# Gated GLA outputs of heads 0 to 2: transposed by DMAs from SyncE's queue, norm weight applied in place

## The edit

For heads 0 to 2, SyncE issues one transposing DMA per tile, from `v_s` to `ogT`, as soon as VectorE has scaled that tile. The issues stand behind the store of the head's final state and ahead of the next head's sample state loads. ScalarE waits for the DMA of a tile before it overwrites that tile. TensorE's transposes and VectorE's ten evictions of these heads go; VectorE instead multiplies the four 128x1184 blocks of `ogT` by the norm weight in place, after its second scan of the `values` stage and after all ten DMAs. The output projection waits for the last of these passes. Head 3 stays as it was. Some semaphores share a name (`ring0` to `ring9`) with other, earlier or later, loads.

```diff
@@ -268,7 +268,7 @@
         HS = [(i, 32 if i == 8 else 128) for i in range(9)]
         PCHUNKS = [(0, 512), (512, 384)]
         PTILES = [(0, 1, 2, 3), (4, 5, 6)]
-        XF = {("p", t): f"xf{t}" for t in range(7)} | {("m", n): f"xf{n % 2}" for n in range(10)}
+        XF = {("p", t): f"xf{t}" if t < 2 else f"ring{t - 2}" for t in range(7)} | {("m", n): f"xf{n % 2}" for n in range(10)}
         CHUNKS = [(0, 384), (384, 384), (768, 416)]
         CTILES = [(0, 1, 2), (3, 4, 5), (6, 7, 8, 9)]
 
@@ -481,9 +481,6 @@
                     if i < 2:
                         for c in range(3):
                             LG(h, i, c)
-                    if h:
-                        for t in ((0, 1), (2, 3), (4, 5), (6, 7), (8, 9))[i] if i < 5 else ():
-                            RT(h - 1, t)
 
             def KN(h, c):
                 b = pick("tr", "kn", h, c)
@@ -633,7 +630,7 @@
                 transposes(b, pv, lambda g: kdup[ki][:T, g].rearrange("p a b -> p (a b)"), 4, T, "ktr", *key)
                 freed[b] = ("kT" + side(key[1]), *key)
 
-            e.wait_ge(*at("ogT", 2, 9))
+            e.wait_ge(*at("gon", 2, 3))
             for blk in range(4):
                 wt = wtile("oa", blk)
                 e.wait_ge(*at(f"w{WN['oa', blk] % 2}", "oa", blk))
@@ -855,7 +852,7 @@
                 def V(i):
                     T = slotT(i)
                     e.wait_ge(*at("pv", h, i))
-                    e.wait_ge(*(at("rtr", h - 1, i) if h else at("ps", 3, 1)))
+                    e.wait_ge(*(at(f"ring{i}", h - 1) if h else at("ps", 3, 1)))
                     if T == 32:
                         for j in range(4):
                             ins = act(v_s[0:32, i, 128 * j:128 * j + 128], psum[BANK["v", h, i]][32 * j:32 * j + 32, 0:128], AF.Copy)
@@ -1184,16 +1181,15 @@
 
                 if h:
                     OG(h - 1)
-                    OGT(h - 1, 0)
-                    OGT(h - 1, 1)
                 scan(0)
-                if h:
-                    OGT(h - 1, 2)
-                    OGT(h - 1, 3)
                 scan(1)
                 if h:
-                    for i in range(4, 10):
-                        OGT(h - 1, i)
+                    for i in range(10):
+                        e.wait_ge(*at(f"ring{i}", h - 1))
+                    for k in range(4):
+                        kk = 4 * (h - 1) + k
+                        e.tensor_scalar(out=ogT[:, kk, :], in0=ogT[:, kk, :], scalar1=gonT[:, kk:kk + 1], scalar2=None,
+                                        op0=ALU.mult).then_inc(*done("gon", h - 1, k))
 
             def queries_keys(h):
                 def mask(c):
@@ -1593,6 +1589,10 @@
                     e.dma_start(out=vwins_o[:, 0:120, :], in_=cv[:, 8:128, :]).then_inc(*dma("kwold", 1))
                 e.wait_ge(*at("Sfin", h, 1))
                 e.dma_start(out=sfin_o[h].rearrange("(c p) e -> p c e", p=128), in_=Sf[:, h]).then_inc(*dma("sfin", h))
+                if h < 3:
+                    for i, T in MS:
+                        e.wait_ge(*at("og", h, i))
+                        e.dma_start_transpose(out=ogT[:, 4 * h:4 * h + 4, i * 128:i * 128 + T], in_=v_s[:T, i, :]).then_inc(*dma(f"ring{i}", h))
 
             e.wait_ge(*at("o", 3, 9))
             for blk in range(4):
```

More of the change, by code:

```diff
@@ L104 @@
     then_inc = wait_ge = matmul = transpose = activation = tensor_tensor = tensor_scalar = _op
-    scalar_tensor_tensor = tensor_tensor_scan = tensor_copy = memset = reciprocal = reduce_sum = dma_start = _op
+    scalar_tensor_tensor = tensor_tensor_scan = tensor_copy = memset = reciprocal = reduce_sum = dma_start = dma_start_transpose = _op
 def build_program():
@@ L1414, in PM @@
                 if s == 0:
-                    e.wait_ge(*at(f"E{g % 2}", "s", g))
+                    e.wait_ge(*at(f"ring{8 + g % 2}", "s", g))
                 for bi in range(2):
@@ L1444, in H2A @@
                 e.wait_ge(*at("ob", blk, s))
-                e.wait_ge(*at(f"hpc{m % 3}", blk, s))
+                e.wait_ge(*at(f"ring{5 + m % 3}", blk, s))
                 hp = (hpb if blk else hpa)[m % 3]
@@ L1615, in tables @@
             def tables(g):
-                e.dma_start(out=Ep[g % 2][:], in_=Ep_d[g]).then_inc(*dma(f"E{g % 2}", "p", g))
-                e.dma_start(out=Es[g % 2][:], in_=Es_d[g]).then_inc(*dma(f"E{g % 2}", "s", g))
+                e.dma_start(out=Ep[g % 2][:], in_=Ep_d[g]).then_inc(*dma(f"ring{8 + g % 2}", "p", g))
+                e.dma_start(out=Es[g % 2][:], in_=Es_d[g]).then_inc(*dma(f"ring{8 + g % 2}", "s", g))
             e.wait_ge(*at("kvf" + side(8), 8))
@@ L1645, in sync @@
                         e.wait_ge(*at("h2", *divmod(m - 3, 9)))
-                    e.dma_start(out=(hpb if blk else hpa)[m % 3][:T, :], in_=h1s[s * 128:s * 128 + T, 512 * blk:512 * (blk + 1)]).then_inc(*dma(f"hpc{m % 3}", blk, s))
+                    e.dma_start(out=(hpb if blk else hpa)[m % 3][:T, :], in_=h1s[s * 128:s * 128 + T, 512 * blk:512 * (blk + 1)]).then_inc(*dma(f"ring{5 + m % 3}", blk, s))
             e.wait_ge(*at("sfin", 3))
```

## The program it belongs to

```python
def gla_layer(h, s0, g_norm, w_in, w_gate_up, b_gate, g_onorm, w_out):
    xn = rmsnorm(h, g_norm)
    proj = xn @ w_in
    q, k, v, r, glow = jnp.split(proj, [...], axis=-1)
    logg = jax.nn.log_sigmoid((glow @ w_gate_up + b_gate).astype(jnp.float32)) / GLA_GATE_TEMP
    ...
    o, S = gla_chunked(q, k, v, logg, s0)
    o = rmsnorm(o, g_onorm.reshape(GLA_HEADS, GLA_DV))
    o = o.reshape(B, L, GLA_VALUE_DIM).astype(h.dtype) * jax.nn.silu(r)
    return h + o @ w_out, S.astype(s0.dtype)
```

## Baseline

| | before |
|---|---|
| time, median of 3 runs | 1286.34 us (1284.73 to 1306.43) |
| profiled execution: span of the slowest core (core 5) | 1284.4 us |
| spans of the 8 cores in it | 1279.7 to 1284.4 us |
| PE (TensorE) busy | 1220.4 us, 95% |
| DVE (VectorE) busy | 562.7 us, 44% |
| ACT (ScalarE) busy | 558.7 us, 43% |
| chain that ended last | PE 88%, DMA 4%, ACT 3% |

### Profiler output for the unedited kernel

How to read it: one execution, slowest core, us unless ns; L and a number is a source line. 1 busy time by engine, 2 the same in 40 slices (tenths; PEclk the granted TensorE clock), 3 DMA queues, 4 the chain that set the end, 5 groups by cost and what they waited for, 6 DMA issues and landing times.

```text
span 1284.4 us, 23701 instructions; the slowest of 8 cores (1279.7 to 1284.4 us)
## 1 busy us (share of the span) xinstructions
PE 1220.4 (95%) x8606; PEld 658.2 (51%) x8606; DVE 562.7 (44%) x947; ACT 558.7 (43%) x1143; POOL 93.6 (7%) x126
## 2 busy tenths in 40 slices
PE   2899999999999999999999999999999999999994
PEld 1565674554464455445544444456655555554442
DVE  3564442135424622561356455532245454555236
ACT  6565434145416631661453334421137364766222
POOL 0000010001000100010001111100000000000001
PEclk9999999999999999999999999999999999999997
DMA  8978684552855574485539999738644456546978
GB/s 250 192 155 148 130 110 97 66 64 85 132 67 66 142 123 62 85 169 78 64 102 190 188 183 187 140 52 132 82 56 76 58 67 93 66 75 128 152 141 276
DMA packets 110776, 151.90 MB, mean 118 GB/s; under 512 B 5448, under 2 KB 84872, under 8 KB 108440
## 3 DMA queue, kind: packets, MB, share of 16 engines
q0 software_dynamic: 84016, 88.65, 47.6%
q1 hardware_dynamic: 26360, 61.60, 17.7%
q10 hardware_dynamic: 288, 0.14, 0.0%
HBM read 193.58 MB, written 29.10 MB: 173 GB/s over the span
## 4 chain that ended last, share of the span: by engine, by line
PE 88%; DMA 4%; ACT 3%; issue 2%; DVE 1%; DVEq 0%; SPq 0%; POOL 0%; ACTq 0%; POOLq 0%
PE ps L344 28%; PE ps L702 17%; PE ps L520 9%; PE ps L647 7%; PE ps L439 3%; PE ps L407 3%; ACT arena L792 3%; PE ps L737 2%; PE ps L451 2%; DMA sb_wbuf<-w_in_a 2%; DMA arena<-xw 2%; PE ps L357 2%; PE ps L345 2%; PE ps L667 2%; PE ps L715 1%
## 5 line engine op out<-in xcount | busy, mean ns | idle before, releaser
L1116 DVE TENSOR_TENSOR arena<-ps,arena 128x512 f32<-128x512 f32 (+8 forms) x344 | 193.6, 569 | 483.1 <-PE ps L521 151.2
L344 PE MATMUL ps<-sb_wbuf,arena 128*128 128x512 bf16 (+1 forms) x1710 | 388.1, 379 | 0.0
L792 ACT ACTIVATE arena<-arena 128x512 bf16<-128x512 f32 (+9 forms) x363 | 263.8, 750 | 276.7 <-DVE arena L1116 209.2
L792 ACT ACTIVATE arena<-ps 128x512 bf16<-128x512 f32 (+9 forms) x343 | 176.4, 553 | 334.5 <-PE ps L345 105.4
L344 PEld LDWEIGHTS ps<-sb_wbuf,arena 128*128 128x128 bf16 (+1 forms) x1710 | 163.4, 98 | 199.6 <-issue 11.0
L702 PE MATMUL ps<-arena,sb_wbuf 128*128 128x384 bf16 (+1 forms) x1440 | 230.0, 313 | 0.0
L702 PEld LDWEIGHTS ps<-arena,sb_wbuf 128*128 128x128 bf16 x1440 | 138.4, 98 | 83.0 <-issue 12.0
L520 PE MATMUL ps<-arena,sb_wbuf 128*128 128x384 bf16 (+1 forms) x720 | 128.1, 330 | 0.0
L1116 DVE TENSOR_TENSOR arena<-ps,sb_gvec 128x512 bf16<-128x512 bf16 (+4 forms) x142 | 105.0, 777 | 46.8 <-PE ps L358 30.1
L1116 DVE TENSOR_TENSOR arena<-arena 128x1024 bf16<-128x1024 bf16 (+3 forms) x120 | 72.8, 613 | 62.5 <-ACT arena L792 58.5
L647 PE MATMUL ps<-sb_wbuf,arena 128*128 128x512 bf16 x432 | 99.1, 379 | 0.0
(11 more groups left out here) (114 smaller groups left out, 836.4 us busy)
## 6 DMA issues: line engine op xcount, KB each, us to landing
sb_wbuf<-w_in_a POOLq DMA_DIRECT2D x26, 1024.0 KB, 18.4
arena<-xw SPq DMA_DIRECT2D x16, 1024.0 KB, 11.2
sb_wbuf<-w_in_b POOLq DMA_DIRECT2D x16, 1024.0 KB, 15.9
arena<-xw SPq DMA_DIRECT2D x36, 256.0 KB, 8.6
sb_wbuf<-w_in_a POOLq DMA_DIRECT2D x16, 512.0 KB, 21.2
arena<-st_in SPq DMA_DIRECT2D x16, 512.0 KB, 14.2
ssamp<-arena SPq DMA_DIRECT2D x16, 512.0 KB, 3.1
sb_wbuf<-w_out_a POOLq DMA_DIRECT2D x8, 1024.0 KB, 20.7
```

The source lines that it names most:

```text
L344: e.matmul(psum[b][:T, 0:nco], lhsT=xTt[:, k, c0:c0 + T], rhs=wt[:, k, wc:wc + nco], start=k == 0, stop=False)
L792: return e.activation(out=out, in_=in_, func=func, **kw)
L1116: return e.tensor_tensor(out=out, in0=in0, in1=in1, op=op)
```

## Measured

Change in run time: +2.1%.

The changed kernel takes 1312.59 us (median of 4 runs, 1311.47 to 1314.0), 1.0212 times the kernel before, with a 95% interval of 1.0196 to 1.0229. It is slower by about 2%, and the interval leaves open whether by more or less than that; the forecast was 1281 us. All ratios compare undisturbed runs alone, while some medians, that of the kernel before among them, take in a run of the chip's slower state.

A forecast was written before the change was run, and what follows sets the result against it. The prediction took TensorE to bound the kernel where the change acts; -6.75 us of transposes plus 3 x 0.5 us of stall gave -5.2 us, hence 1281 us, range 1277 to 1318.

The forecast's parts named there:

- TensorE bounds the stage and 6.75 us of transposes leave its stream: Values stages: TensorE busy throughout; removing transposes of heads 0 to 2 saves 0.45 us x 5 x 3 = 6.75 us.
- VectorE's four weight passes for ten evictions cost nothing: VectorE, values stage: it has slack for exchanging ten evictions for four weight passes, so nothing was counted.
- The later state loads cost nothing: SyncE's queue: state loads start behind the transposes but are needed only in the gate stage; no cost counted.
- About 0.5 us of stall a head, 1.5 us in the sum: Values stage, first tile: waiting for the transposing DMA stalls about 0.5 us per head, entered as 3 x 0.5.
- ten tiles by bytes fit into 33 us: Values stage: ten 128 KB tiles equal 2.5 state loads of 512 KB by bytes, fitting about 33 us.
- The 5 us allowed for it: Values stage: the first transposing DMA was assumed to land some 5 us after VectorE releases its tile.
- The way to the slower side: Each transfer costs about 4.5 us, tenth lands near 368, TensorE stalls 13 us in three heads; slower by over 2%: 0.32.

## Afterwards

### Why the prediction was wrong

The main cause of the slowdown: ScalarE may evict the first value tile of a head only when the first transposing DMA has read the old tile, and that DMA landed 10 us after its issue in heads 1 and 3 and 15 us in head 2, where the forecast allowed about 5. TensorE, which can go on for only one more tile, stopped for 6.9, 11.7 and 7.0 us. With the same transfers and that wait taken away, by transposing other data, the kernel took 1279.93 us, 0.9949 of before; with the wait kept it took 1312.59 us. The landing was late because the DMA engines were busy with GpSimd's load of the next weights, and in head 2 also because of the cache copies and the state store issued just before on SyncE's queue: with the weight load held back until the first transpose had landed, and the transposes issued ahead of that store and those copies, the first one landed within 2.5 us in head 2 too and the kernel took 1279.58 us.

- **TensorE bounds the stage and 6.75 us of transposes leave its stream: right.** In that last kernel nothing stalls, and the three values stages measure 33.63, 33.62 and 33.65 us for 35.92 us before, 6.86 us less together.
- **VectorE's four weight passes for ten evictions cost nothing: right.** They take 1.84 us a head behind all ten DMAs, and the query and key projections did not wait for them.
- **The later state loads cost nothing: right.** They started some 25 us later (342.73 for 318.11 in head 1), and no engine's waits name them; the kernel without the stalls took its 1279.58 us with these loads begun at 343.56 in head 1.
- **About 0.5 us of stall a head, 1.5 us in the sum: wrong, the step that failed.** It measured 9.35, 14.11 and 9.97 us, 33.4 us together (stage lengths less the unstalled ones), in head 1 made of 6.88 us of pause, 1.63 us of the third tile at the 1.2 GHz level after it, and 0.80 us of gate matmuls at the pace of ScalarE's evictions. 33.4 - 6.9 = 26.5 us is the slowdown; the spans grew by 26.0 us. The step had checked a throughput: ten tiles by bytes fit into 33 us, and they did, all landed 22.6 us after the first issue. What TensorE needs early is only the first landing, and that is a latency beside a load already in flight. The 5 us allowed for it came from no measured transfer; the nearest one, state loads on the same queue beside the same weight load, landed after 13.8 us in the kernel before. Bytes may have been the wrong measure as well: a tile is about 547 packets of some 240 B, while those state loads moved some 1950 B a packet; that larger pieces would have been in time is not shown. GpSimd's load of the next weights starts 4.7 us before the first transpose, at the old place, and takes the engines just then. With that load held back until the first transpose had landed, the first one landed 2.5 us after its issue in heads 1 and 3, and their stages fell to 33.7 and 34.2 us.
- **Head 2 was not told apart: missed.** There the two 480 KB cache copies and the 512 KB state store stand ahead on the same queue; the store landed 17.0 us after its issue, at 459.7, and the first eviction followed at 462.49. The kernel before already had it: the same store landed after 17.4 us there, where no engine waited for it, and the stores ahead of heads 1 and 3 after 4.4 and 4.7 us. With only the weight load held back until the first landing the kernel took 1289.31 us, and head 2's stage was still about 9 us too long; with the transposes issued ahead of store and copies as well, 1279.58 us, 0.9952 of before.
- **The way to the slower side, each transfer as dear as a whole state load and the tenth late: near in time (1318 us) by luck, wrong in mechanism.** In head 1 the tenth had landed by 345.1, not 368, 17 us before the stage ended; only the first held TensorE up. Nor was it a matter of transposing: plain copies of the same tiles in pieces of 256 B took 1313.29 us.

The Trainium skill, page "DMA: Bandwidth & Descriptors", section "Issuing engines are not separate DMA queues", says that DMAs started by different engines run on the same 16 DMA engines and interleave. The runs agree: the first transfer from SyncE's queue landed after 2.5 us instead of 10 us when GpSimd's load was held back. The Trainium skill, page "Advanced Engine Details and Errata", section "X-Bar Transpose (TRN2)", says that transposing DMAs are as fast as regular ones. The runs agree for plain copies of these tiles in pieces of 256 B: the kernel took 1313.29 us with them and 1312.59 us with the transposes.

### What to carry to other kernels

When work moves from an engine to a DMA, ask first when the first landing is needed and what is in flight at that moment, on the same queue and on all others; that the bytes fit into the stage says nothing of it. Here the same change turned from 2% slower to 0.5% faster when a weight load with time to spare waited for the first small transfer and the state store and the cache copies went behind it. A load must not be held back too long either: held until the fifth transfer had landed, the weights became the new wait, of 6.4 us in head 1, and the kernel took 1305.53 us.

### What the runs showed of the hardware

- A transposing DMA of 128x512 bf16 lands 2.3 to 2.5 us after its issue where no other load runs and is issued in about 1.2 us; beside GpSimd's 2 MB weight load it takes 10 us and about 2.0 us (medians of the 30: 9.9 and 1.98 us).
- A pause costs TensorE more than its length: it counts 108.70 us busy in the three values stages after the change for 107.76 us before, with 120 transposes fewer, because the third tile, at the 1.2 GHz level behind the pause, took 5.03, 4.93 and 5.57 us for 3.40.
- A 512 KB state store whose median landing is 3.9 us took 17.0 us behind two 480 KB copies between tensors in HBM (17.4 us in the kernel before), and 12.7 us with no weight load beside it.
